# Merging the attention maximum into the distance step of a hybrid decoder layer

### What does this kernel compute?

```python
s = einsum('btkgd,bskd->bkgts', q, k) * (HEAD_DIM_A ** -0.5)
s = s - slopes * dist
s = where(valid, s, -inf)
m = maximum(max(s, axis=-1, keepdims=True), sink)
p = exp(s - m)
denom = sum(p, axis=-1, keepdims=True) + exp(sink - m)
o = einsum('bkgts,bskd->btkgd', p / denom, v)
```

### What does the change do?

ScalarE now copies the queries out of PSUM with a per-head factor taken from the constants (`HD ** -0.5` divided by the head's slope). VectorE then uses one `tensor_tensor_reduce` for each head: it adds the distances to the scores, multiplies by the slope, writes the result, and keeps the maximum, started from the sink, in `mx`. The separate `tensor_reduce` over the four heads and the drain before it go. In the first tile the first 128 keys are left out of the operation and only filled by `memset`.

```diff
+C_QS = C_SLOPE_S + 1
+C_END = C_QS + 8
...
+    for b in range(8):
+        c[:, C_QS + b] = HD ** -0.5 / np.array(slopes())[4 * (2 * (b // 4) + i // HD) + b % 4]
...
-                        copy(qaT[:, b, 0:CT], ("fm", c, b), ps[:, 0:CT], HD ** -0.5)
+                        copy(qaT[:, b, 0:CT], ("fm", c, b), ps[:, 0:CT], cst[:, C_QS + b:C_QS + b + 1])
...
-            TS(nsink[:, :], nsink[:, :], -1.0, None, ALU.mult)
+            TS(nsink[:, :], sink[:, :], -1.0, None, ALU.mult)
...
+                            lo = P if c == 0 and t == 0 else 0
                             for i in range(2):
-                                last = STT(Pb[:, n % 2, 2 * g + i, :], dist, SL[4 * q + 2 * g + i], ps[:, i * 256:(i + 1) * 256],
-                                           ALU.mult, ALU.add)
+                                h = 2 * g + i
+                                last = v.tensor_tensor_reduce(Pb[:, n % 2, h, lo:2 * P], ps[:, i * 256 + lo:(i + 1) * 256], dist[:, lo:2 * P],
+                                                              SL[4 * q + h], sink[:, 4 * q + h:4 * q + h + 1], ALU.add, ALU.max,
+                                                              mx[:, s, h:h + 1])
                             done(last, key)
-                        dve.drain()
                         if c == 0 and t == 0:
                             v.memset(Pb[:, n % 2, :, 0:P], NEG)
-                            dve.drain()
-                        v.tensor_reduce(mx[:, s, :], Pb[:, n % 2, :, :], axis=AX.X, op=ALU.max)
                         dve.drain()
-                        STT(nm[:, s, :], mx[:, s, :], -1.0, nsink[:, 4 * q:4 * q + 4], ALU.mult, ALU.min)
+                        TS(nm[:, s, :], mx[:, s, :], -1.0, None, ALU.mult)
                         dve.drain()
```

More of the change, by code:

```diff
@@ L44 @@
 C_SLOPE_S = C_DIST_S + 128
-C_END = C_SLOPE_S + 1
+C_QS = C_SLOPE_S + 1
+C_END = C_QS + 8
 RING = 17
@@ L471, in build @@
         bg = sb("bg", [P, HB])
+        sink = sb("sink", [P, HA])
         nsink = sb("nsink", [P, HA])
@@ L848, in sp_program @@
                         sp.dma_start(bg[:, :], a["bg"]).then_inc(d_par, 16)
-                        sp.dma_start(nsink[:, :], a["sinks"].partition_broadcast(P)).then_inc(d_par, 16)
+                        sp.dma_start(sink[:, :], a["sinks"].partition_broadcast(P)).then_inc(d_par, 16)
                         sp.dma_start(nsinkP[:, :], a["sinksP"]).then_inc(d_par, 16)
```

### What does the profiler show before the change?

The page is one execution under the profiler, slowest core; times in us unless marked ns, Lnnn a source line. Parts: engine busy times, 40 slices in busy tenths (PEclk is TensorE's granted clock), DMA queues, the critical chain, the costliest instruction groups (busy, mean ns, idle before and its releaser), DMA issues.

```text
span 3573.6 us, 33119 instructions
## 1 busy us (share of the span) xinstructions
PE 2798.8 (78%) x9988; PEld 1774.9 (50%) x9988; DVE 2797.6 (78%) x5748; ACT 737.5 (21%) x1783; POOL 2090.9 (59%) x1820
## 2 busy tenths in 40 slices
PE   8888779889787999788999677988878645655555
PEld 6777656556663666453665254645656211111111
DVE  0641697997889968977889998989778877777776
ACT  1321012432212123223211111422211110001001
POOL 0000066777667756765666777777766756555553
PEclk9999889899899989898999888998989877777787
DMA  4124389999999999989999999999999999999997
GB/s 152 49 73 172 121 353 420 420 388 410 421 420 418 407 377 371 373 319 371 420 414 420 364 406 387 420 415 400 406 421 420 406 355 379 426 426 426 426 426 321
DMA packets 305119, 1297.15 MB, mean 363 GB/s; under 512 B 35384, under 2 KB 44624, under 8 KB 252048
## 3 DMA queue, kind: packets, MB, share of 16 engines
q0 software_dynamic: 260352, 1082.25, 75.0%
q1 hardware_dynamic: 44592, 212.80, 15.2%
HBM read 1279.33 MB, written 17.66 MB: 363 GB/s over the span
## 4 chain that ended last, share of the span: by engine, by line
DVE 29%; PE 29%; DMA 22%; POOL 7%; issue 7%; DVEq 4%; ACT 1%; PEldq 0%; ACTq 0%; SPq 0%; PEld 0%; POOLq 0%
PE bank L1032 10%; DVE ringb L1550 8%; DMA ringb<-in_uv,eidx 8%; PE vsum L942 7%; POOL ringb L761 5%; DMA ringb<-in_v,eidx 5%; DVE acc L1596 5%; PE bank L1072 2%; DMA wring<-in_uv,eidx 2%; PE bank L1229 2%; DVE scT L1972 2%; PE n2p L1032 1%; DMA qkb<-in_uv,eidx 1%; DVE Pbb L1653 1%; DMA arena<-in_uv,eidx 1%
## 5 line engine op out<-in xcount | busy, mean ns | idle before, releaser
L942 PE MATMUL vsum<-ringb,diag 128*128 128x512 f32 x1748 | 948.2, 684 | 329.8 <-ACT diag L1276 198.4
L761 POOL DMA_INDIRECT ringb<-in_u,eidx x661 | 737.7, 1116 | 781.8 <-DVE eidx L1665 454.2
L761 POOL DMA_INDIRECT ringb<-in_v,eidx x683 | 757.9, 1110 | 287.4 <-issue 182.4
L1550 DVE SCALAR_TENSOR_TENSOR ringb<-ringb,n2p 128x1024 f32<-128x1024 f32 x661 | 781.4, 1217 | 52.9 <-DMA vgb<-in_xp 17.9
L942 PEld LDWEIGHTS vsum<-ringb,diag 128*128 128x128 f32 x1748 | 352.8, 214 | 820.9 <-issue 469.4
L1032 PE MATMUL bank<-wring,nTb 128*128 128x256 f32 (+1 forms) x2768 | 627.5, 387 | 23.0 <-DMA wring<-in_w 19.8
L1032 PEld LDWEIGHTS bank<-wring,nTb 128*128 128x128 f32 (+1 forms) x2768 | 497.9, 182 | 156.3 <-issue 27.9
L1596 DVE SCALAR_TENSOR_TENSOR acc<-ringb,wgt,acc 128x1024 f32<-128x1024 f32 x324 | 415.8, 1283 | 28.0 <-DMA ringb<-in_v,eidx 24.7
L1276 ACT ACTIVATE diag<-cst,wgt 128x128 f32<-128x128 f32 x535 | 205.6, 398 | 869.6 <-DVE wgt L1566 630.0
L746 POOL DMA_INDIRECT ringb<-in_uv,eidx x156 | 231.4, 1483 | 184.7 <-DVE vgb L1596 95.3
L1550 DVE SCALAR_TENSOR_TENSOR ringb<-ringb,oab 128x1024 f32<-128x1024 f32 x156 | 190.8, 1225 | 97.9 <-DMA ringb<-in_uv,eidx 97.9
(11 more groups left out here) (380 smaller groups left out, 3684.8 us busy)
## 6 DMA issues: line engine op xcount, KB each, us to landing
wring<-in_w SPq DMA_DIRECT2D x152, 1024.0 KB, 7.8
ringb<-in_v,eidx POOLq DMA_INDIRECT x683, 12.6
ringb<-in_u,eidx POOLq DMA_INDIRECT x661, 12.5
n2t<-scratch_n SPq DMA_DIRECT2D x14, 512.0 KB, 6.6
oab<-in_xp SPq DMA_DIRECT2D x4, 1024.0 KB, 6.8
bTb<-in_keysT SPq DMA_DIRECT2D x4, 1024.0 KB, 11.4
vgb<-in_xp SPq DMA_DIRECT2D x4, 1024.0 KB, 8.8
arena<-in_s SPq DMA_DIRECT2D x8, 512.0 KB, 9.0
```

Of the source, the lines that this page charges most:

```text
L761: pool.indirect_dma_start(out=ring[r], out_offset=None, in_=a["u"] if kind == "u" else a["v"], in_offset=place)\
L942: last = mm(out[:, g * 512:(g + 1) * 512], lhs, row[:, g * 512:(g + 1) * 512], start=(x == first), stop=(x == end))
L1550: STT(row, row, 1.0, n2, ALU.mult, ALU.mult, accum_out=dg[:, m % 2, at:at + 1]).then_inc(used(("u", x))[0], 1)
```

### How long did it take before?

| | before |
|---|---|
| median of 3 executions | 3583.99 us (3574.93 to 3592.32) |
| profiled execution: time, span | 3575.54 us, 3573.6 us |
| TensorE matmul busy | 2798.8 us, 78% of the span |
| VectorE busy | 2797.6 us, 78% |
| GpSimd busy | 2090.9 us, 59% |
| ScalarE busy | 737.5 us, 21% |
| moved by DMA | 1297.15 MB, mean 363 GB/s |
| chain that ended last | VectorE 29%, TensorE 29%, DMA 22%, GpSimd 7%, issue 7% |

### Did it help?

New time over old: 1.0058, so slower.

| | before | after |
|---|---|---|
| median | 3586.07 us (3570.12 to 3593.73, 11 runs) | 3606.46 us (3599.93 to 3613.53, 11 runs) |
| ratio | 1 | 1.0058, 95% interval 1.0043 to 1.0074 |
| profiled execution: time, span | 3575.54 us, 3573.6 us | 3609.3 us, 3607.4 us |
| VectorE busy | 2797.6 us | 2768.7 us |
| TensorE matmul busy | 2798.8 us | 2815.8 us |

A forecast was written before the change was run, and what follows sets the result against it. It took a TensorE, ScalarE and VectorE chain to bound the first chunk and gathered rows the later ones. Gains of 3 us there and 2 to 4 us later sum to 5 to 7 us, giving 3578 us, range 3560 to 3598.

The forecast's parts named there:

- 5 to 7 us of gain: Whole kernel: the first-chunk and later-step gains summed, 0.2%, within the spread of the runs.
- A step is shorter by about 0.9 us: Each of VectorE's 32 attention steps: a 1.22 us maximum and a drain go, 0.33 us of accumulator reads come.
- the 29 foreseen: VectorE's time over all 32 steps: 29 us less, little of it on the path that sets the end.
- the 417 assumed: VectorE's merged operation: costs what the old addition did, 0.417 us for 256 columns.
- the 0.33 counted: Each step: an accumulator read added to each of four operations, 4 x 0.083 = 0.33 us.
- 3 us of it come off the chain of the first chunk: First chunk, before the gathers: the maximum stands on the chain three times, 3 x 0.9 = 3 us gained.
- 2 to 4 us from the 24 later steps: Later chunks: a tenth to a fifth of 22 us counts, as TensorE and DMA have less room than VectorE.
- VectorE's 22 us there: Later chunks: VectorE time saved over the 24 later steps, only a tenth to a fifth counted as gain.
- The strongest way to the other side: All 32 steps: merged operation at the scan's rate, 0.65 us longer a step, about 3605 us; slower by over 0.5%: 0.10.

### Why was the prediction wrong?

The prediction was 3578 us, within 3560 to 3598, from 5 to 7 us of gain. The changed kernel took 3606.5 us against 3586.1, a loss of 20.4 us.

**The main cause is where the tiles lie, which the prediction did not weigh.** It added up instructions and took the rate of the gathers, 420 GB/s in the full stretches, as fixed. That put the layout, the addresses at which the tiles start, at nothing, without a reason given, and this is the step that failed. The edit's 8 columns of constants and its new tile move the tiles that receive gathered rows, most of all the ring of buffers, by 96 bytes a partition, off a multiple of 256. The kernel before with nothing but unused tiles, so that everything lies where the change puts it, took 3603.8 us (ratio 1.0052, 1.0034 to 1.0069) and fell to 413 GB/s as the changed one did. The changed kernel with the ring put on a multiple of 256 took 3590.4 us and was back at 420. The DMA engines' share in that stretch (560 to 700 us) is 1.02 to 1.03 in all of them: they are full, and the kernel with only its tiles moved shows that a slower rate there lengthens the span. The Trainium skill, page "DMA: Bandwidth & Descriptors", section "How a descriptor splits into AXI transactions", says that a descriptor that does not start on a multiple of 256 bytes costs extra beats of 32 bytes. By that page a row of 4,096 bytes that starts 96 bytes past one takes 131 beats against 128, 2.3% more (an estimate). The page tells it of reads, and here the moved side is written; the measured loss was 1.7% as the change has it (413 of 420) and 2.4% with the ring and the tiles behind it moved alone (410 of 420), so the trace agrees in kind. It doesn't agree in amount: 128 bytes past a multiple would take 132 beats by the same working, 3.1% more (an estimate), and the rate was 410 again.

**"A step is shorter by about 0.9 us": right.** It was 0.99 us, 3.19 to 2.20 us, and VectorE's busy time fell by 28.9 us for the 29 foreseen. The merged operation took 481 ns for 256 columns, not the 417 assumed, but in the records each starts about 0.40 us after the one before, together with the read of the accumulator (84 ns; both start at 166.19 us in one step of the first chunk). From the first of the four to the end of the last read it took 1.70 us, where the four additions had taken 1.41: 0.29 us more, for the 0.33 counted.

**"3 us of it come off the chain of the first chunk": the maxima left the chain, but the stage got longer.** TensorE ran more of that stage at the lower of its two clock levels (1.2 GHz instead of 2.4): the granted clock from 95 to 230 us was 0.80 in both profiles of kernels with the merged operation there, and 0.85 to 0.89 in the six profiles of kernels with the old computation there. The last two projection units of 32 matmuls took 9.54 and 9.46 us where they had taken 7.10. The first of these two took 7.10 us in all six with the old computation, the second in five of them.

What lowers the clock is open. In the changed kernel TensorE had stood idle 2.12 and 2.16 us, waiting for VectorE's reductions, just before its clock was at the low level from 175 to 185 us (20 matmuls there, 40 in the kernel before). In the kernel before it had waited 3.11 and 1.81 us at the same place and kept the high level. So the new idle times were not longer in sum. And with the old computation and only the tiles moved as the change moves them, TensorE waited 3.11 and 1.17 us and was at the low level from 175 to 185 us all the same, with 9.31 us for the projection unit. So the merged operation is not needed for a fall at this place.

The whole stage took 142.0 us in both profiles with the merged operation, instead of 134.6 to 138.9 in the six without. With the old computation back in the first chunk alone (ring on a multiple of 256), the kernel took 3585.4 us instead of 3590.4, by ratios to the kernel before 1.0005 and 1.0015; their intervals overlap, so a cost of 3.6 to 5 us from this chunk is likely rather than shown. The starts of the gathers don't settle it: GpSimd waited 461.0 us for the first routed rows with the merged operation everywhere and 456.6 us with the old one in the first chunk, but 460.2 us with the old one everywhere, all on the same addresses.

**"2 to 4 us from the 24 later steps": no gain was seen.** With the merged operation in those 24 steps only, the kernel took 3585.4 us; with it nowhere, on the same addresses of the large tiles, 3582.6 us; the intervals of the two ratios overlap. VectorE's 22 us there thus look like room and not a limit, as TensorE's 132.81 busy us of 140 and the full DMA (420 GB/s) had said.

**The strongest way to the other side was the wrong one.** It had the merged operation run at the scan's rate and make VectorE's step longer, for 3605 us. The time is met within 2 us by luck, and the mechanism is refuted: the step became shorter.

The parts add up roughly. The layout costs, by the kernels above, 0.52%, 18.6 us of 3584 (old computation, new addresses), and the computation 0.20%, 7.2 us (ratios 1.0015 and 0.9995, both on the same addresses): 25.8 us, against 0.58% or 20.8 us for the whole change, whose interval reaches from 15.4 to 26.5 us. The layout's share is shown. That of the computation is the less certain one: at the addresses that the change gives it is 0.06%, 3606.5 against 3603.8 us, which the noise covers.

### What carries over to other kernels?

When a kernel's long stretches are full of DMA, ask of every edit what it allocates, and list the start addresses of the tiles that transfers write before costing the instructions: here 96 bytes ahead of them cost 18.6 us, while the 28.9 us of VectorE work that the edit saved brought no gain that the runs show. Time a change of computation against a partner with the same layout, or the layout's cost is booked to the computation. And where an engine works in turn with TensorE, read the granted clock of that stage beside the chain: here the stage with less VectorE work had the lower clock (0.80 against 0.85 to 0.89) and was the longer one.

### What did the runs show of the hardware?

- Gathered rows of 4 KB: 420 GB/s when the ring starts on a multiple of 256 bytes, 413 when it and the tiles behind it start 96 past one and the large tiles ahead are aligned, 410 when those ahead are not aligned either, and 410 as well at 128 past one. For the 8 KB rows of the last chunk the rates were 426 or 427, 425 and 421.
- `tensor_tensor_reduce` ran as a custom operation with a PSUM operand: 481 ns for 256 columns and 349 ns for 128, and 84 ns for the read of its accumulator, where the plain addition took 417 ns for 256.
- The same 32 matmuls of 256 columns took between 7.10 and 9.54 us: 7.10 where the granted clock was at its upper level, up to 9.54 where it was at the lower for part of the time (0.60 from 145 to 155 us).
